# Decay exponents from cumulative sums spread over partitions by DMA, in a gated DeltaNet layer on eight cores

**Trace summary.** The page is one execution under the profiler, slowest core; times in us unless marked ns, Lnnn a source line. Parts: engine busy times, 40 slices in busy tenths (PEclk is TensorE's granted clock), DMA queues, the critical chain, the costliest instruction groups (busy, mean ns, idle before and its releaser), DMA issues. The chain is left out here.

```text
span 591.7 us, 10622 instructions; the slowest of 8 cores (587.7 to 591.7 us)
## 1 busy us (share of the span) xinstructions
PE 541.0 (91%) x4002; PEld 432.6 (73%) x4002; DVE 347.6 (59%) x690; ACT 299.0 (51%) x704; POOL 218.0 (37%) x266
## 2 busy tenths in 40 slices
PE   0489899999999899999999999999989999998992
PEld 0367778777778677888888888878777778876761
DVE  0345656556899655545425456679985543436664
ACT  4543574545656433555435444665554345547640
POOL 2255656755101520322426366720043040402730
PEclk9999899999999999999999999999999999998997
DMA  8992122626222550202011332542244322228970
GB/s 233 317 335 99 35 73 54 133 57 140 81 72 72 140 146 4 71 1 73 28 45 37 77 93 73 130 93 73 79 141 91 85 72 72 73 81 230 281 227 35
DMA packets 49203, 62.85 MB, mean 106 GB/s; under 512 B 28288, under 2 KB 36864, under 8 KB 48128
## 3 DMA queue, kind: packets, MB, share of 16 engines
q1 hardware_dynamic: 49152, 62.17, 36.7%
HBM read 55.34 MB, written 6.82 MB: 105 GB/s over the span
## 5 line engine op out<-in xcount | busy, mean ns | idle before, releaser
L1459 POOL TENSOR_TENSOR w_lo<-w_raw,w_hi 128x256 fp32r<-128x256 f32 x144 | 118.3, 853 | 230.0 <-ACT w_hi L809 227.6
L512 PE MATMUL bank<-h_lo,w_hi 128*128 128x512 f32 (+1 forms) x432 | 169.7, 398 | 0.0
L512 PE MATMUL bank<-h_hi,w_hi 128*128 128x512 f32 (+1 forms) x432 | 167.2, 392 | 1.0 <-ACT w_hi L809 1.0
L512 PE MATMUL bank<-h_hi,w_lo 128*128 128x512 f32 (+1 forms) x432 | 115.9, 391 | 0.0
L512 PEld LDWEIGHTS bank<-h_hi,w_hi 128*128 128x128 f32 x432 | 82.6, 191 | 20.8 <-issue 9.5
L512 PEld LDWEIGHTS bank<-h_lo,w_hi 128*128 128x128 f32 x432 | 82.6, 191 | 14.3 <-issue 3.3
L1082 DVE SCALAR_TENSOR_TENSOR cvv<-pre,cw,cvv 128x512 f32<-128x512 f32 x96 | 77.2, 804 | 26.9 <-ACT cvv L830 25.6
L512 PEld LDWEIGHTS bank<-h_hi,w_lo 128*128 128x128 f32 x432 | 75.5, 192 | 14.4 <-issue 1.0
L809 ACT ACTIVATE w_hi<-w_raw 128x1024 fp32r<-128x1024 f32 x48 | 50.7, 1055 | 46.1 <-PE bank L512 33.2
L1082 DVE SCALAR_TENSOR_TENSOR kc<-pre,cw,kc 128x512 f32<-128x512 f32 x48 | 43.1, 899 | 25.6 <-ACT kc L830 24.8
L822 ACT ACTIVATE pre<-bank 128x512 f32<-128x512 f32 x48 | 28.2, 588 | 21.5 <-PE bank L512 20.5
(11 more groups left out here) (226 smaller groups left out, 936.5 us busy)
## 6 DMA issues: line engine op xcount, KB each, us to landing
w_raw<-in_w_all SPq DMA_DIRECT2D x56, 512.0 KB, 4.5
v<-in_ada_mod SPq DMA_DIRECT2D x4, 1024.0 KB, 17.7
n_dram<-nv SPq DMA_DIRECT2D x16, 256.0 KB, 3.7
blk<-in_w_all SPq DMA_DIRECT2D x8, 512.0 KB, 7.4
nv<-in_x SPq DMA_DIRECT2D x4, 512.0 KB, 7.4
tx<-in_x SPq DMA_DIRECT2D x4, 512.0 KB, 12.0
kc<-in_ada_mod SPq DMA_DIRECT2D x2, 1024.0 KB, 22.9
t_dram<-blk SPq DMA_DIRECT2D x4, 512.0 KB, 3.5
```

What stands on the lines that cost most here:

```text
L512: i = mm(bank[n % 2][:, 0:QCOLS] if kind == "q" else bank[n % 2][:, :], w[:, t % 2, k * P:(k + 1) * P], src[:, k, cols], start=(r == 0), s ...
L1459: i = tt(w_lo[:, n % 2, j:j + 256], w_raw[:, n % 2, j:j + 256], w_hi[:, n % 2, j:j + 256].bitcast(F32), ALU.subtract)
```

**Old kernel.**

| what | before |
|---|---|
| time, median of 3 runs (us) | 593.23 (593.22 to 594.76) |
| profiled execution: its own time; span of the slowest core (us) | 593.4; 591.7 |
| TensorE busy (us, share of the span) | 541.0 (91%) |
| VectorE / ScalarE / GpSimd busy (us) | 347.6 / 299.0 / 218.0 |
| first TensorE matmul starts (us) | 17.31 |
| exponent product, line 624: 16 products of two passes, busy (us); mean of one pass (ns) | 16.7; 603 |
| store of N to DRAM, 256 KB: issue to landing (us) | 3.7 |
| DMA queue of the loads: share of 16 engines' span | 36.7% |

**Reference program.**

```python
h = rms_norm(x, norm_w) * (1.0 + scale) + shift          # scale, shift, gate = silu(c) @ ada_w + ada_b
q, k, v, z, b, a = split_cols(h @ w_in)                  # q, k, v: causal short convolution, then SiLU
g = -jnp.exp(a_log) * jax.nn.softplus(a + dt_bias)
gc = jnp.cumsum(g, axis=-1)                              # within a chunk
rel = gc[..., :, None] - gc[..., None, :]
decay = jnp.exp(jnp.where(incl, rel, -jnp.inf))
A = jnp.where(strict, jnp.einsum('bhnid,bhnjd->bhnij', kb, k) * decay, 0.0)
...                                                      # solve (A + I), scan over chunks, output projection
y = rms_norm(x + gate * y, final_norm_w)
```

**Modification.** The cumulative sums of g are computed once, in both layouts: with tokens in the columns (copied out, stored to `gc_dram`) and with tokens in the partitions (negated, `neg_gc`). Both are taken from the middle of the chunk (`from_mid`). For each half head a DMA reads four rows of `gc_dram` into all partitions, GpSimd sets what lies below the diagonal to -1e30, and ScalarE takes Exp with `neg_gc` as bias, chunk by chunk. The product at line 624 and the product with `upto` at line 1475 go. In the head the mean square of row tile 7 gets a step of its own, VectorE instead of ScalarE scales tile 7, the first modulation block is loaded ahead of the first weight tile and summed earlier, and one step of the modulation is merged.

```diff
@@ -213,11 +213,14 @@
         mod_b = sb("mod_b", [P, 3, KT])
         ba_sum = sb("ba_sum", [32, 16])
         y_ss = sb("y_ss", [P, 2])
+        neg_gc = sb("neg_gc", [P, HEADS, NCH])
 
 
 
         ap, kt = scratch[:, 0, 0:GH, :], scratch[:, 0, GH:, :]
-        gu = scratch[:, 1, 0:HCH, :]
+        gc_row = [scratch[:, 1, n * HCH:(n + 1) * HCH, :] for n in range(2)]
+        gc_rows = v01[0:HEADS * NCH, 0, 0, 0:P]
+        from_mid = v01[:, 0, HCH, 0:P]
         decays = [pm[:, n].rearrange("p c w -> p (c w)").rearrange("p (c t) -> p c t", c=HCH) for n in range(2)]
         o_junk = ap[:, 0:2, :].rearrange("p a t -> p (a t)")
         blk_v = blk[:, :, :].rearrange("p s (i j) -> p s i j", i=BLK)
...
@@ -358,6 +362,7 @@
                 eng.wait_ge(S["h_lo_pool"], n + 1 - dve_parts)
 
         blk_gap = BLK * (P + 1)
+        gc_dram = nc.dram_tensor("gc_dram", (HEADS * NCH, P), F32).ap()
         n_dram = nc.dram_tensor("n_dram", (HEADS, NCH * NBLK * blk_gap), F32).ap()
         t_dram = nc.dram_tensor("t_dram", (GROUPS, 2, P, BLK * BLK), F32).ap()
 
@@ -408,6 +413,18 @@
                     wait(sp, "gate_summed", k - 4)
                 sp.dma_start(gate_buf[k % 4], ada_gate[k]).then_inc(gate_in[k % 4], 16)
 
+            def load_row(e):
+                h, half = divmod(e, 2)
+                if e == 0:
+                    sp.wait_ge(S["gc_rows_out"], 1)
+                    sp.dma_start(gc_dram, gc_rows).then_inc(S["gc_stored"], 16)
+                    sp.wait_ge(S["gc_stored"], 16)
+                wait(sp, "decay_exp", e - 1)
+                wait(sp, "merge_d", 2 * GH * (h // GH))
+                at = (h * NCH + half * HCH) * P
+                row = bass.AP(gc_dram.tensor, at, [[0, P], [P, HCH], [1, P]])
+                sp.dma_start(gc_row[e % 2], row).then_inc(row_in[e % 2], 16)
+
             def store_n(h, half):
                 sp.wait_ge(S["n_done"], 2 * h + half + 1)
                 chunks = slice(half * HCH, (half + 1) * HCH)
...
@@ -440,9 +457,9 @@
                 sp.dma_start(x_t[t], x[t * P:(t + 1) * P, :]).then_inc(x_in[t], 16)
             for t in range(4, NCH):
                 sp.dma_start(x_t[t], x[t * P:(t + 1) * P, :]).then_inc(x_in[t], 16)
+            sp.dma_start(mod_b[:, :, :], mod_rows).then_inc(S["mod_in"], 16)
+            load_ada(0)
             load_tile(0)
-            load_ada(0)
-            sp.dma_start(mod_b[:, :, :], mod_rows).then_inc(S["mod_in"], 16)
             sp.dma_start(wba_raw, w_ba).then_inc(S["wba_in"], 16)
             sp.dma_start(valid_ch[:, :], valid.partition_broadcast(P)).then_inc(S["valid_in"], 16)
             for d in range(1, KT):
...
@@ -466,6 +483,10 @@
                         if side[2] == 0 and side[1] % GH > 0:
                             load_blocks(side[1] - 1)
                         store_n(side[1], side[2])
+                    elif side[0] == "exponents":
+                        load_row(2 * GH * side[1])
+                    elif side[0] == "decay" and (2 * side[1] + side[2] + 1) % (2 * GH) > 0:
+                        load_row(2 * side[1] + side[2] + 1)
                     elif side[0] == "spread":
                         g, pair = side[1:]
                         if pair == 0:
...
@@ -579,16 +600,18 @@
                                start=(k == 0), stop=(k == KT - 1))
                 p.then_inc(S["mod_mm"], 1)
 
-            for n in range(3):
-                turn_x(n)
+            turn_x(0)
+            turn_x(1)
             sum_mod(0)
+            turn_x(2)
+            sum_mod(1)
             for k in range(1, KT + 1):
                 if k < KT:
-                    sum_mod(k)
                     turn_x(2 * k + 1)
                 first_projection(k - 1, 0)
                 if k + 1 < KT:
                     turn_x(2 * k + 2)
+                    sum_mod(k + 1)
                 first_projection(k - 1, 1)
 
             def turn_rows():
...
@@ -601,7 +624,9 @@
             def decay_sums():
                 pe.wait_ge(S["g_step"], 4)
                 gt = g_tab[:, :, :].rearrange("p u c -> p (u c)")
-                for i, m in enumerate((upto[:, :], after[:, :], ones[:, :])):
+                pe.wait_ge(S["mid_done"], 1)
+                mm(bank[VALUES][0:HEADS * NCH, 0:P], gt, from_mid, start=True, stop=True).then_inc(S["sums_mm"], 1)
+                for i, m in enumerate((upto[:, :], after[:, :], ones[:, :], from_mid)):
                     p = mm(bank[GRAM][:, i * 64:(i + 1) * 64], m, gt, start=True, stop=True)
                 p.then_inc(S["sums_mm"], 1)
 
@@ -614,15 +639,6 @@
                 for c in range(HCH):
                     p = nc.tensor.transpose(bank[TURN][:, c * P:(c + 1) * P], src[:, c * P:(c + 1) * P], ident[:, :])
                 p.then_inc(S["turned"], 1)
-
-            def decay_exponents(h, half):
-                e = 2 * h + half
-                pe.wait_ge(S["gu_done"], e + 1)
-                wait(pe, "decay_exp", e)
-                if e == 2 * GH:
-                    wait(pe, "x_out", NCH)
-                mm(bank[DECAY][:, :], after[:, :], gu.rearrange("p c t -> p (c t)"), start=True, stop=True
-                   ).then_inc(S["decay_mm"], 1)
 
             def gram(h, half):
                 e = 2 * h + half
...
@@ -860,12 +874,16 @@
 
             def decay_exp(h, half):
                 e = 2 * h + half
-                act.wait_ge(S["decay_mm"], e + 1)
+                act.wait_ge(S["row_masked"], e + 1)
+                act.wait_ge(S["neg_gc_out"], 1)
                 wait(act, "n_done", e - 1)
                 wait(act, "dec7_done", h)
                 if e == 2 * GH:
                     wait(act, "merge_d", 2 * GH)
-                go(decays[half].rearrange("p c t -> p (c t)"), bank[DECAY][:, :], ACT.Exp).then_inc(S["decay_exp"], 1)
+                for c in range(HCH):
+                    p = go(decays[half][:, c, :], gc_row[half][:, c, :], ACT.Exp,
+                           bias=neg_gc[:, h, half * HCH + c:half * HCH + c + 1])
+                p.then_inc(S["decay_exp"], 1)
 
             def queries(g, part):
                 if part == 0:
...
@@ -944,8 +962,7 @@
                 go(h_hi[:, k, half * HALF:(half + 1) * HALF], hf[n % 4], ACT.Copy).then_inc(S["h_done"], 1)
 
             act.wait_ge(S["x_pow"], 2)
-            for t in (5, 7):
-                go(x_t[t], x_t[t], ACT.Copy, scale=xrs[:, t:t + 1]).then_inc(S["x_scaled_act"], 1)
+            go(x_t[5], x_t[5], ACT.Copy, scale=xrs[:, 5:6]).then_inc(S["x_scaled_act"], 1)
             split_hi(0)
             act.wait_ge(S["wba_in"], 16)
             go(wba[:, :, 0:16], wba_raw, ACT.Copy).then_inc(S["wba_split"], 1)
@@ -974,6 +991,10 @@
 
             def decay_tables():
                 act.wait_ge(S["sums_mm"], 1)
+                go(gc_rows, bank[VALUES][0:HEADS * NCH, 0:P], ACT.Copy).then_inc(S["gc_rows_out"], 1)
+                act.wait_ge(S["sums_mm"], 2)
+                go(neg_gc[:, :, :].rearrange("p u c -> p (u c)"), bank[GRAM][:, 192:256], ACT.Copy, scale=-1.0
+                   ).then_inc(S["neg_gc_out"], 1)
                 for i, tab in enumerate((e_gc, e_kd, e_gl)):
                     go(tab[:, :, :].rearrange("p u c -> p (u c)"), bank[GRAM][:, i * 64:(i + 1) * 64], ACT.Exp
                        ).then_inc(S["tables_done"], 1)
...
@@ -1234,15 +1255,13 @@
                 dve.wait_ge(S["mod_mm"], d + 1)
                 nc.vector.transpose(mod_t[:, d, :], bank[MOD_BANK][:, d * 64:(d + 1) * 64]).then_inc(S["mod_turned"], 1)
                 dve.wait_ge(S["mod_turned"], d + 1)
-                dve.wait_ge(S["mod_in"], 16)
-                tt(mod[:, :, d], mod_t[:, d, 0:64:BLK], mod_b[:, 0:2, d], ALU.add).then_inc(S["mod_done"], 1)
-                dve.wait_ge(S["mod_done"], 2 * d + 1)
-                stt(out=mod[:, 1, d:d + 1], in0=mod[:, 1, d:d + 1], scalar=1.0, in1=mod_b[:, 2, d:d + 1],
-                    op0=ALU.add, op1=ALU.mult).then_inc(S["mod_done"], 1)
-
-            def scale_x(half):
-                dve.wait_ge(S["x_pow"], half + 1)
-                for t in (4, 6) if half else range(4):
+                ts(mod[:, 0, d:d + 1], mod_t[:, d, 0:1], mod_b[:, 0, d:d + 1], None, ALU.add).then_inc(S["mod_done"], 1)
+                ts(mod[:, 1, d:d + 1], mod_t[:, d, BLK:BLK + 1], mod_b[:, 1, d:d + 1], mod_b[:, 2, d:d + 1],
+                   ALU.add, ALU.mult).then_inc(S["mod_done"], 1)
+
+            def scale_x(part):
+                dve.wait_ge(S["x_pow"], part + 1)
+                for t in ((0, 1, 2, 3), (4, 6), (7,))[part]:
                     ts(x_t[t], x_t[t], xrs[:, t:t + 1], None, ALU.mult).then_inc(S["x_scaled"], 1)
 
             def scale_h(n):
...
@@ -1272,8 +1291,11 @@
                 tt(h_lo[:, k, cols], hf[n % 4], h_hi[:, k, cols].bitcast(F32), ALU.subtract
                    ).then_inc(S["h_lo_dve"], 1)
 
-            scale_x(0)
-            scale_x(1)
+            for part in range(3):
+                scale_x(part)
+            dve.wait_ge(S["mod_in"], 16)
```

(60 more changed lines are left out.)

**Estimate beforehand.** The prediction took TensorE to bound the kernel where the decay exponents are made; 14.4 + 1.3 - 0.7 - 3.5 = 11.5 us saved gave 581.5 us, range 574.5 to 588.

**Outcome.** The kernel now needs 4.7% more time.

The changed kernel takes 622.0 us (median of 4 runs, 620.28 to 623.94), the kernel before 593.88 us in the same series; the ratio is 1.0473, 95% interval 1.0438 to 1.0509. The forecast was 581.5 us. Medians here are over all runs of a kernel, while ratios and their intervals leave out slow runs, in which some cores took longer at a lower granted clock.

A forecast was written before the change was run, and what follows sets the result against it.

The forecast's parts named there:

- Most of what is added is hidden: Decay stage: added ScalarE, GpSimd and DMA work fits idle time, mostly hidden; later rows, queued behind stores, may cost 1 us.
- GpSimd has idle time: Decay stage: the four selects added on GpSimd fall in time when that engine is idle, so most is hidden.
- 16 products of 0.9 us, 14.4 us in all, come off the path: Decay exponents on TensorE: removing 16 two-pass float32 products saves some 0.9 us each, 14.4 us in all.
- The sums cost 0.7 us: Cumulative sums of g: two small products, made once in place of the exponent products, cost about 0.7 us.
- the first row 2 to 3 us: First decay: row waits behind a weight tile, first Exp at about 90.5 us, not 85.31; TensorE loses 2 to 3 us.
- The head gives 1.3 us: Head, before the projection: splitting off the last tile saves about 1.5 us, counted as 1.3 for the second modulation block.
- The way in which it could end slower: Every row late for ScalarE: evacuations held 1.2 us in 16 slots, another 5 us at first; about 596 us, chance 0.06.

**Why the prediction was wrong.**

The main cause of the 28 us is order on two in-order queues, with two delays that hide each other. ScalarE has to wait for nearly every masked row, because GpSimd takes the select, which masks the row, behind the weight split of the same slot, and because the row's load is issued behind a store that waits for VectorE: 58.2 us of ScalarE's waits, where it waited 23.0 us for the exponent product in the kernel before. Putting the selects ahead of the split alone left 617.8 us, loading the rows ahead of the store alone 621.0 us, and both together 596.2 us beside 595.4 us for the kernel before. With only one of the two undone, the other still sets when the Exp starts.

- **Most of what is added is hidden, since each decay is made about a slot before VectorE needs it, and later rows may cost 1 us.** This step failed. It looked at when VectorE needs the decay, but the Exp stands in ScalarE's queue ahead of the Tanh, the squares and the next weight split, and these lead to what TensorE needs next. ScalarE stood still 58.2 us in 15 places, and TensorE then waited 12.3 us for keys that VectorE finishes from the Tanh and 12.3 us for VectorE's N, where it had waited 0 and 1.3 us. The trace shows the order: ScalarE idled 4.19 us for an Exp that started at 122.02 us, and the Tanh behind it started at 123.20 us, though VectorE had finished its input at 121.1 us. The Trainium skill, "TensorE: Matmul & The Clock Gate", in its section "Architectural detail: the array is 16× 32×32, not 1× 128×128", says that the queues of ScalarE and VectorE are strictly first in, first out; the trace agrees for ScalarE, by these rows.
- **GpSimd has idle time.** True and beside the point: it is busy for 35% of the span in the changed kernel. In the kernel before, its product for an Exp was begun a slot ahead (104.35 us for the Exp at 108.82 us); the change put the select into the slot of its use, behind a 2.8 to 3.7 us split that itself waits for ScalarE. The code showed it: GpSimd's call `mask_g(e + 1)`, for the next half head, became `mask_row(2 * side[1] + side[2])`, for the present one.
- **16 products of 0.9 us, 14.4 us in all, come off the path.** The direction was right, the size was off: with the products left out of the kernel before, and the masked g given to Exp in their place, the time fell by 5.8 us (588.8 for 594.5 us). TensorE's busy time fell by 12.2 us and its idle time rose by 7.1 us, as it then waited for VectorE's N and its keys. In the kernel before, TensorE hardly waited in this stage (busy for 32.0 of 32 us from 78 to 110 us), but the engines that fed the next steps had little to spare.
- **The sums cost 0.7 us, the first row 2 to 3 us.** The first Exp was forecast at 90.5 us and started at 93.36 us on the slowest core, where the sums of g also started 3.8 us later than on the slowest core of the kernel before (80.06 for 76.24 us); ScalarE waited 6.6 us for it. Its price in TensorE's time was not measured by itself.
- **The head gives 1.3 us.** Not decided: put alone into the kernel before, the new head had a ratio of 0.9976 to it, with an interval of 0.9942 to 1.0009 that holds 1 and the forecast gain alike. TensorE still starts on the second modulation block at 28.47 us, as before (28.45 us).
- **The way in which it could end slower**, every row too late for ScalarE, was named, but priced at 596 us. With its own terms (1.2 us in each of 16 slots and 5 us at the first, on top of the other terms of the sum) it comes to about 602 us, so the sum was wrong as well. The waits were 3.9 us on average (58.2 us in 15) and up to 6.6 us, and TensorE's clock came down with its pauses: in the decay stretches the granted clock was 0.86 (78 to 110 us) and 0.90 (360 to 410 us), a mix of the levels of 1.2 and 2.4 GHz, where the kernel before had 1.00 in both. Behind the pause of 2.09 us that ended at 95.94 us the projection's matmuls stepped by 0.43 us until 100.7 us, and by 0.24 us from there. So TensorE's busy time rose although work was taken from it: 544.7 us beside 528.8 us in the run that had only lost the products. Of these 15.9 us, 13.2 are the same 1296 projection matmuls taking longer (457.5 for 444.3 us).

In the kernel with the selects first and the rows loaded early the loss is undone; why it does not reach the 588.8 us of the kernel without the products is open. Late rows behind the first aren't the reason: with two rows of each half of the heads loaded and masked once, and reused for the other six decays, it still took 597.0 us. In the profiles of these two kernels the fastest core took 584.1 and 587.2 us, near the 582.2 to 586.6 us of the cores without the products, but the slowest took 594.4 and 595.2 us, and the slowest core sets the time. What parts the cores was not found.

**What to carry to other kernels.**

When work moves to an engine that has idle time, look at where it stands in that engine's queue and in its consumer's, and at what it stands behind: the slot of lead that the old work had is part of its cost. Where two delays are in series, undo both before either is called harmless: the selects ahead of the weight split alone left the ratio to the kernel before at 1.034, the rows loaded early alone at 1.043, and both together brought it to 1.000. And time freed on the busiest engine is worth only what the next engine can follow: leave the work out once and measure, before counting it in full.

**What the runs showed of the hardware.**

The 256 KB row load, one stretch of DRAM read into all partitions, took 5.8 us to land at the median in the changed kernel, and 4.5 or 7.1 us on different cores of one execution of the kernel with the selects first, while the store of N of the same size took 2.3 us in the changed kernel and 3.7 us in the kernel before. The row loads leave 0.42 us behind the store of N, which had waited for VectorE (store at 122.16 us, VectorE's N ready at 122.13 us, load at 122.58 us). The Trainium skill, "DMA: Bandwidth & Descriptors", in its section "Anatomy of one DMA — SWDGE (gpsimd) path", says that a wait on a semaphore happens on the issuing sequencer ahead of dispatch; the trace agrees, by these rows. An Exp of 128 columns takes 387 ns and four of them in a row 1.28 us, where one of 512 columns took 0.60 us.
